# Latent tokens in halves around each norm of a two-block transformer kernel

**Profile.** How to read it: one execution, slowest core, us unless ns; L and a number is a source line. 1 busy time by engine, 2 the same in 40 slices (tenths; PEclk the granted TensorE clock), 3 DMA queues, 4 the chain that set the end, 5 groups by cost and what they waited for, 6 DMA issues and landing times.

```text
span 3204.6 us, 36987 instructions
## 1 busy us (share of the span) xinstructions
PE 3013.0 (94%) x15120; PEld 2409.7 (75%) x15120; DVE 1502.1 (47%) x2181; ACT 997.5 (31%) x1631; POOL 306.6 (10%) x395
## 2 busy tenths in 40 slices
PE   6999999998799999979999899997987999989997
PEld 5867778785588888858887578884766678778886
DVE  6548352424655554255555533336555544343333
ACT  2222222222421221235554422223364443232222
POOL 2011010102400000042330200002000000000000
PEclk9999999999899999989999999998998999999999
DMA  6324211111243443112211243322221123323331
GB/s 225 112 62 142 72 56 56 33 53 40 72 139 124 120 131 99 55 48 56 57 52 47 61 134 126 98 86 66 76 66 60 61 83 97 102 80 92 99 95 64
DMA packets 82232, 271.97 MB, mean 85 GB/s; under 512 B 11407, under 2 KB 14777, under 8 KB 81408
## 3 DMA queue, kind: packets, MB, share of 16 engines
q1 hardware_dynamic: 73296, 248.55, 25.6%
q0 software_dynamic: 7280, 16.68, 1.8%
q10 hardware_dynamic: 1488, 4.38, 0.3%
HBM read 267.36 MB, written 8.95 MB: 86 GB/s over the span
## 4 chain that ended last, share of the span: by engine, by line
PE 83%; DVE 8%; ACT 5%; issue 1%; DMA 1%; POOL 1%; ACTq 0%; DVEq 0%
PE bank L574 24%; PE bank L575 24%; PE bank L577 20%; PE bank L579 3%; PE bank L687 3%; PE bank L620 2%; PE bank L765 2%; PE bank L755 1%; DVE total L1505 1%; PE bank L661 1%; PE bank L662 1%; DVE small L1750 1%; DVE x_lat_lo L1474 1%; DVE w_lo L1418 1%; ACT w_hi L957 1%
## 5 line engine op out<-in xcount | busy, mean ns | idle before, releaser
L574 PE MATMUL bank<-x_lat_hi,w_hi 128*128 128x512 f32 x2128 | 871.9, 410 | 63.9 <-DVE x_lat_lo L1474 52.2
L575 PE MATMUL bank<-x_lat_lo,w_hi 128*128 128x512 f32 x2128 | 838.7, 394 | 0.0
L1418 DVE TENSOR_TENSOR w_lo<-w_raw,w_hi 128x1024 fp32r<-128x1024 f32 (+3 forms) x410 | 479.4, 1170 | 624.0 <-ACT w_hi L957 622.8
L577 PE MATMUL bank<-x_lat_hi,w_lo 128*128 128x512 f32 x1862 | 733.9, 394 | 0.0
L957 ACT ACTIVATE w_hi<-w_raw 128x1024 fp32r<-128x1024 f32 (+3 forms) x410 | 400.9, 979 | 518.3 <-PE bank L579 454.4
L574 PEld LDWEIGHTS bank<-x_lat_hi,w_hi 128*128 128x128 f32 x2128 | 404.4, 190 | 194.7 <-issue 82.3
L575 PEld LDWEIGHTS bank<-x_lat_lo,w_hi 128*128 128x128 f32 x2128 | 405.6, 191 | 77.2 <-issue 4.3
L577 PEld LDWEIGHTS bank<-x_lat_hi,w_lo 128*128 128x128 f32 x1862 | 354.4, 190 | 77.9
L574 PE MATMUL bank<-x_ctx_hi,w_hi 128*128 128x256 f32 x864 | 257.5, 298 | 5.2 <-DVE x_ctx_lo L1474 2.8
L575 PE MATMUL bank<-x_ctx_lo,w_hi 128*128 128x256 f32 x864 | 247.4, 286 | 0.0
L1429 DVE CUSTOM_DVE_ANT_0 dot_out<-w_raw,cond 128x1024 bf16<-128x1024 f32 x176 | 219.1, 1245 | 11.1 <-DMA w_raw<-in_ada 7.5
(11 more groups left out here) (331 smaller groups left out, 4006.2 us busy)
## 6 DMA issues: line engine op xcount, KB each, us to landing
w_raw<-in_w SPq DMA_DIRECT2D x180, 512.0 KB, 3.6
w_raw<-in_ada SPq DMA_DIRECT2D x88, 512.0 KB, 4.3
w_raw<-in_in SPq DMA_DIRECT2D x62, 512.0 KB, 3.6
w_raw<-in_ret_in SPq DMA_DIRECT2D x48, 512.0 KB, 3.6
w_raw<-in_na_qkv SPq DMA_DIRECT2D x24, 512.0 KB, 3.7
w_raw<-in_w SPq DMA_DIRECT2D x24, 384.0 KB, 3.1
w_raw<-in_ret_out SPq DMA_DIRECT2D x32, 256.0 KB, 2.6
scale_w<-in_ada_scale ACTq DMA_DIRECT2D x2, 2048.0 KB, 20.1
```

The costliest lines, as they stand in the source:

```text
L574: matmul(o, hi, x[0][:, k, :], start=k == 0, stop=False)
L575: matmul(o, hi, x[1][:, k, :], start=False, stop=False)
L577: matmul(o, lo, x[0][:, k, :], start=False, stop=False)
L1418: tensor_tensor(w_lo[:, slot, 0:n], w_raw[:, i % NRAW, 0:n], w_hi[:, slot, 0:n].bitcast(F32), ALU.subtract).then_inc(s["w_used"], 1)
```

**Timings so far.**

| what | value |
|---|---|
| median of three runs (lowest to highest) | 3205.53 us (3204.32 to 3206.91) |
| the profiled execution: its time, its span | 3205.85 us, 3204.6 us |
| mean granted TensorE clock | 0.974 |
| busy share: TensorE (PE), its weight loads, VectorE (DVE), ScalarE (ACT), POOL | 94%, 75%, 47%, 31%, 10% |
| chain that ended last, by engine | PE 83%, DVE 8%, ACT 5% |
| VectorE split of weights (w_lo), 410 instructions | 479.4 us busy |
| reciprocals and weights on the chain: DVE total, DVE w_lo | 1%, 1% of the span |

**Task.**

```python
for i in range(DEPTH):                       # DEPTH = 2; context tokens only in layer 0
    a_lat = modulate(h_lat, m_lat[0], m_lat[1])
    y_ctx, y_lat = mixer(a_ctx, a_lat)       # 0: retention, 1: neighbourhood
    h_lat = layer_norm(DEEPNORM_ALPHA * h_lat + m_lat[2] * y_lat, ln_g[i, 0], ln_b[i, 0])
    f_lat = swiglu(modulate(h_lat, m_lat[3], m_lat[4]), ffn_w13[i], ffn_w2[i])
    h_lat = layer_norm(DEEPNORM_ALPHA * h_lat + m_lat[5] * f_lat, ln_g[i, 1], ln_b[i, 1])
h = rms_norm_2(x, g_mix)                     # second block
x = x + merged @ w_out                       # merged: the three gated mixers
u = rms_norm_2(x, g_ffn) @ w_gu
x = x + (jax.nn.silu(gate) * up) @ w_down
return rms_norm_2(x, g_final)
```

**Modification.** Latent columns get two more names, halves LA and LB of 256 columns each. In the last stage before a norm the products are made for LA, LB and, where there is one, CTX as separate products in a staggered order (LB some blocks behind LA); the lags are in the diff. Each group's norm starts as background pieces once its own last product is made. In the first stage behind a norm, two or three blocks are multiplied together, feature tile by feature tile, first for LA, then LB, then CTX. The stages concerned hold, in 512-wide matmuls of before, 96, 144, 120, 144, 192 and 144 at the ends and 48, 72, 72, 72 and 72 at the beginnings. Scaling is fused into one VectorE instruction with the multiplication by the inverse root; POOL makes the residual stream behind it. For the last layer norm (ln3) the sum of squares of the RMS norm that follows it (mix) is part of the same pieces. Extra weight cells, in space that is free in those stages, hold blocks that are live longer. The output gets a buffer of its own, over x_lat, and is stored in pairs of tiles per half. The 96 scratch columns (small) move to the top of the on-chip memory. The diff, cut to its core:

```diff
-CTX, LAT = 0, 1
-TOKENS = {CTX: NCTX, LAT: NLAT}
-START = {CTX: 0, LAT: NCTX}
-COLS = {g: slice(START[g], START[g] + TOKENS[g]) for g in (CTX, LAT)}
+CTX, LAT, LA, LB = 0, 1, 2, 3
+HALF = NLAT // 2
+TOKENS = {CTX: NCTX, LAT: NLAT, LA: HALF, LB: HALF}
+START = {CTX: 0, LAT: NCTX, LA: NCTX, LB: NCTX + HALF}
+COLS = {g: slice(START[g], START[g] + TOKENS[g]) for g in TOKENS}
 BOTH, ONLY_LAT = (LAT, CTX), (LAT,)
+PARTS = {BOTH: (LA, LB, CTX), ONLY_LAT: (LA, LB)}
+WHOLE = {CTX: CTX, LAT: LAT, LA: LAT, LB: LAT}
...
+EXTRA_CELLS = {"down0": (3,), "na_out": (4, 5, 6), "down1": (), "out": (4, 5), "down2": ()}
+CELL_AFTER = {3: [("ret_out", 3, 7, 0)], 4: [("na_v", 7, 0), ("merge", 7, 2, 1)],
+              5: [("na_v", 7, 0), ("merge", 7, 2, 1)], 6: [("na_v", 7, 0)]}
+
+LATE_BLOCKS = {"ffn0": 2, "na": 3, "ffn1": 3, "dil": 3, "ffn2": 3}
+STAGE_TICKS = {"ret_out": 2, "down0": 3, "na_out": 3, "down1": 3, "out": 3, "down2": 3}
+LATE_TICKS = 9
...
+def staggered(n, groups, lags):
+
+    for step in range(n + max(lags)):
+        for g, lag in zip(groups, lags):
+            if 0 <= step - lag < n:
+                yield step - lag, g
...
+    def _staggered(self, name, key, block, kt, groups, lags, first=0):
+        self.orders[name] = [(first + i, g) for i, g in staggered(KD - first, groups, lags)]
+        self.stage_keys[name] = key
+        made = {}
+        for o, g in self.orders[name]:
+            if o not in made:
+                made[o] = self._block(*block, o, kt=kt)
+            self._product(made[o], "dve", *key, o, g)
+
...
+        self._staggered("ret_out", ("ret_out", RET_HEADS - 1), ("ret_out", RET_HEADS - 1), 4, PARTS[BOTH], (0, 2, 4))
...
+        self._ffn(0, BOTH, (0, 1, 2))
...
+        self._staggered("na_out", ("na_out",), ("na_out",), KD, PARTS[ONLY_LAT], (0, 3), NLIN)
+        self._ffn(1, ONLY_LAT, (0, 4))
...
+        self._staggered("out", ("out",), ("out_2",), KD, PARTS[ONLY_LAT], (0, 2))
+        self._ffn(2, ONLY_LAT, (0, 2))
...
+    def cell_free(self, block):
+
+        before = [self.of_block[b] for b in self.cells_before[block]]
+        after = [self.number[key] for key in CELL_AFTER.get(self.block_cells[block], ())]
+        return max([n + 1 for n in before + after if n < self.first_of[block]], default=0)
...
+        def tile_product(o, halves, kt, x, ready, k):
+            hi, lo = (t[:, k * P:(k + 1) * P] for t in halves)
+            T.wait_ge(*ready(k))
+            matmul(o, hi, x[0][:, k, :], start=k == 0, stop=False)
+            matmul(o, hi, x[1][:, k, :], start=False, stop=False)
+            if k < kt - 1:
+                matmul(o, lo, x[0][:, k, :], start=False, stop=False)
+            else:
+                matmul(o, lo, x[0][:, k, :], start=False, stop=True).then_inc(s["product"], 1)
...
+        def together(keys, x, ready, ticks):
+
+            begun = [begin_product(key) for key in keys]
+            ticked = 0
+            for k in range(KD):
+                for o, halves, kt in begun:
+                    tile_product(o, halves, kt, x, ready, k)
+                while ticked < ticks * (k + 1) // KD:
                     bg.tick()
                     ticked += 1
...
         def layer_norm(name, g):
-            n, at = TOKENS[g], NORM_AT[name, g]
+            yield
             T.wait_ge(s["total"], TOTAL_AT[name, g])
             T.wait_ge(s["constants_set"], 1)
             free(4, (s["centred"], KD * (LN_AT[name, g] + 1)))
-            matmul(banks[4][:, 0:n], ones_mean[:, :], total[g], start=True, stop=True).then_inc(s["mean"], 1)
+            matmul(banks[4][:, 0:TOKENS[g]], ones_mean[:, :], total[g], start=True, stop=True).then_inc(s["mean"], 1)
+            yield
+            yield
+            yield from square_sums(name, g)
+            if name == "ln3":
+                yield
+                yield from square_sums("mix", g)
+            for _ in range(KD // 2):
+                yield
+
+        def square_sums(name, g):
             for k in range(KD):
...
+        def stage_end(stage, key, x, ready, norm, sums=None):
+
+            before = None
+            for o, g in sched.orders[stage]:
+                product((*key, o, g), x[g], ready(g), STAGE_TICKS[stage])
+                if before and before[0] < KD - 1:
+                    square_sum(sums, before[1], before[0])
+                if sums:
+                    before = o, g
+                if o == KD - 1:
+                    norms[g] = bg.append(norm(g))
+
+        def stage_start(keys, name, groups):
+
+            for g in PARTS[groups]:
+                bg.finish(norms[g])
+                together([(*key, g) for key, of in keys if g in PARTS[of]], X[g], x_ready(name)(g), LATE_TICKS)
...
-        at_once(layer_norm("ln0", LAT))
-        bg.append(layer_norm("ln0", CTX))
         bg.append(iter(range(2)))
-        ffn(0, "ln0")
-        at_once(layer_norm("ln1", LAT))
-        bg.append(layer_norm("ln1", CTX))
+        ffn(0, "ln0", lambda g: layer_norm("ln1", g))
         neighbourhood()
-        at_once(layer_norm("ln2", LAT))
         bg.append(relative_bias())
-        ffn(1, "ln2")
-        bg.drain()
-        at_once(layer_norm("ln3", LAT))
-        mix_sums()
+        ffn(1, "ln2", lambda g: layer_norm("ln3", g))
         second_mixers()
         merge()
-        ffn(2, "ffn", "final")
+        ffn(2, "ffn", lambda g: rms_norm("final", g), "final")
+        bg.drain()
 
...
+        def take_free(made):
+
+            end = min(weights["taken"] + AHEAD, len(sched.block_item))
+            while weights["split"] < end and sched.cell_free(weights["split"]) <= made:
+                split_block()
...
+            if name == "ln3":
+                for k in range(KD):
+                    h = H[g][:, k, :]
+                    V.wait_ge(s["inverse"], NORM_AT[name, g] + 1)
+                    V.wait_ge(s["squared"], SQ_AT[name, g, k] + 1)
+                    scalar_tensor_tensor(h, h, vc("ln_g", 3 * KD + k), total[g], ALU.mult, ALU.mult).then_inc(s["ln3_scaled"], 1)
+                    if k % 2:
+                        yield
+                yield from mix_norm(g)
+                return
 
...
             def begin(k):
-                h = H[g][:, k, :]
+                scaled_free(name, g, k)
                 V.wait_ge(s["inverse"], NORM_AT[name, g] + 1)
-                tensor_tensor(h, h, total[g], ALU.mult).then_inc(s["normalised"], 1)
+                V.wait_ge(s["norm_vec"], NORM_VEC_AT[name])
+                scalar_tensor_tensor(scaled[k % 2], H[g][:, k, :], norm_vec[:, row, k:k + 1], total[g],
+                                     ALU.mult, ALU.mult).then_inc(s["ln_scaled"], 1)
...
+        def stage_end(stage, key, evict, norm):
+            for o, g in sched.orders[stage]:
+                if g == LA:
+                    take(0)
+                take_free(sched.number[(*sched.stage_keys[stage], o, g)])
+                bg.tick(STAGE_TICKS[stage])
+                evict((*key, o, g), o, g)
+                if o == KD - 1:
+                    norms[g] = bg.append(norm(g))
+
+        def stage_start(stage, groups, evict_part):
+            for _ in range(LATE_BLOCKS[stage]):
+                take(0)
+            for g in PARTS[groups]:
+                bg.finish(norms[g])
+                bg.tick(LATE_TICKS)
+                evict_part(g)
+                take_free(sched.late[stage, g])
...
+        def residual(name, g):
+
+            for k in range(KD):
                 h = H[g][:, k, :]
-                if layer is None:
-                    G.wait_ge(s["normalised"], at + k + 1)
-                    tensor_scalar(h, h, vc("ln_g", which * KD + k), vc("ln_b", which * KD + k), ALU.mult, ALU.add).then_inc(s["h_scaled"], 1)
-                elif (name, g) in H_BASE:
-                    G.wait_ge(s["ln_scaled"], LN_SCALED[name, g] + k + 1)
-                    tensor_scalar(h, h, norm_vec[:, 4, k:k + 1], norm_vec[:, 5, k:k + 1], ALU.mult, ALU.add).then_inc(s["h_scaled"], 1)
-
-            yield from one_apart(KD, begin, lambda k: None)
-
-        def ffn(layer):
...
-        for k in range(KD):
-            S.wait_ge(s["rms_scaled"], RMS_BASE["final"] + k + 1)
-            nc.sync.dma_start(out[:, k, :], tmp[:, k % 2, :]).then_inc(s[f"stored_out{k % 2}"], 16)
-        for i in range(2):
-            S.wait_ge(s[f"stored_out{i}"], 16 * (KD // 2))
+        for g in PARTS[ONLY_LAT]:
+            cols = slice((g == LB) * HALF, (g == LB) * HALF + HALF)
+            for k in range(0, KD, 2):
+                S.wait_ge(s["rms_scaled"], RMS_BASE["final", g] + k + 2)
+                nc.sync.dma_start(out[:, k:k + 2, cols], out_tiles[:, k:k + 2, cols]).then_inc(s["stored_out"], 16)
+        S.wait_ge(s["stored_out"], 16 * KD)
```

More of the change, by code:

```diff
@@ L104, in _linear, with _late @@
             self._product(b, by[g] if isinstance(by, dict) else by, *key, g)
[L106 to L112, removed]
+    def _late(self, stage, blocks, parts):
```

(130 more changed lines are left out.)

574 lines of the change are left out of this document (319 added, 255 removed).

**Estimate beforehand.** TensorE, 94% busy, was taken to bound the kernel, but with 90.9 us idle around the norms. 3205.5 - 46 (idle time) + 12 (split pairs) - 22 (clock) gave about 3150 us, range 3105 to 3188 us.

**Outcome.** Change in run time: +1.7%.

The changed kernel takes 3259.01 us (median of four runs, 3258.76 to 3259.24) against 3205.27 us before: 53.7 us more, a ratio of 1.0167 with a 95% interval of 1.0149 to 1.0185. The change was forecast to save 55 us; it costs about that.

A forecast was written before the change was run, and what follows sets the result against it.

The forecast's parts named there:

- The norms' chains do not vanish: Around the six norms: 35 us stay exposed at five inner norms, 10 us at the tail; 46 of 90.9 us idle go.
- Matmuls beside the gaps would run nearer full speed: Beside the idle gaps at the norms, matmuls that run at the low clock would speed up, saving 22 us.
- Split pairs cost 12 us: At about 1,180 split matmuls: two 256-wide ones cost 0.01 us more than one 512-wide, 12 us in all.
- A tail of 10 us: At the final norm, from issue of the last matmul to the span's end: 10 us, 19.4 us before.
- VectorE is shared by both halves: At the half norms: chains of 8 to 9 us run against their cover while both halves share VectorE.
- The way to slower: Norm pieces between evictions and weight splits hold TensorE up, 9 us per half norm, twelve: about 3257 us; slower 0.08.

**Why the prediction was wrong.**

The change normed the latent columns in halves (half A the first 256 columns, half B the others), so that half A's norm runs under half B's last products and half B's under half A's first ones. It made the kernel 53.7 us slower, 3259.0 us against 3205.3 us. The prediction was 3150 us.

**The main cause: what TensorE waits for was put behind other work in the programs of the engines that serve it, and the largest such piece has nothing to do with a norm.** With the pieces of the second block's relative bias moved twelve ticks later (a tick advances the queued background work by one piece), and nothing else, the kernel took 3233.9 us: 25.1 of the 53.7 us. The ticks that advance half B's norm beside the first products also reach the bias pieces queued behind it. Their matmuls stood in TensorE's program where the table wasn't yet loaded and held up every product behind them (gaps of 9.7 and 7.0 us), and what followed ran at the lower clock (0.70 on average over 43 us; 0.98 with the pieces later).

**The next two causes.** With the evictions of the first products (their copies out of PSUM) a little ahead and the weight splits one block further ahead as well, the time was 3226.0 us, 8.0 us less. With the pass that the change moved from VectorE to POOL (the residual stream times the inverse root) also cut to 4 of its 256 columns, it was 3215.1 us, another 10.9 us. This pass follows VectorE's tiles one by one, so it runs beside the tiles of the same half: at the second norm VectorE makes half B's tiles from 1437.0 to 1448.7 us and POOL starts its eight passes over them from 1437.5 to 1448.7 us. The low part of a tile (what is left of it beside its rounded high part) took 0.73 us on average beside POOL and 0.48 us without; with the pass cut, the mean over the layer norms' tiles fell from 0.68 to 0.52 us. That POOL also hands over its other work sooner was not separated from this. What then remains above the kernel before is 9.5 us, and it was not isolated. In that last kernel TensorE still stands 41.6 us in the six gaps in front of half B and the context, where the changed kernel has 55.1 us. The dearer narrow matmuls are worth 15 us by their issue distances (0.120 us twice against 0.227 us, 1,176 times), the tail gives 9.7 us back, so the halved chains themselves would come out at a few us either way; that is a sum, not a run.

Step by step:

- *The norms' chains do not vanish, 35 us stay exposed at the five inner norms and 10 us at the tail, so 46 us of idle time go.* The step that failed. TensorE's idle time rose by 51.9 us. What the step looked at did fall, and by more than forecast: the waits for normed latent tiles from 52.2 to 15.0 us, those for the sums behind mean and squares from 34.1 to 26.3 us, the idle end of the kernel from 16.6 to 8.0 us, 53.6 us in all. But it counted only the data chain of each half against its cover and put at nothing what other waits would grow in its place: for evictions of the first products from 0.4 to some 56 us, for the low parts of weights from 13.8 to 49.3 us, for the bias tables from none to 16.7 us, some 108 us in all (each gap is counted by what ended it, so part of a chain can hide in these); with a small rest that makes the 51.9 us. It left out that VectorE and ScalarE work through one list each: the eviction of half B's last product stands behind tiles of half A, those of half A's first products behind half B's tiles, weight splits behind half A's tiles, and the context's norm, which ran under the first latent products, comes third. At the second norm the changed kernel gains 26 us on the one before between the end of the last stage and half A's first products, and gives that back at half B and the context (gaps of 8.8 and 8.1 us; 12.1 and 12.6 us at the first norm). That the order alone is to blame for these is not shown: with two pieces fewer ahead of the evictions the kernel gained 10.8 us, and at the third norm the gap was then ended by half B's own tile.
- *Matmuls beside the gaps would run nearer full speed, 22 us.* The other way: the mean granted clock fell from 0.974 to 0.967 as the idle time grew. With the two bias gaps gone it was 0.973.
- *Split pairs cost 12 us.* Right in kind, 15 us by the medians; no run measures it alone.
- *A tail of 10 us.* Right: 9.7 us against 19.4 us.
- *VectorE is shared by both halves.* Said, and not priced. Halving a tile doesn't halve its time: centring (taking the mean off) takes 0.41 us for 256 columns and 0.68 us for 512. The Trainium skill, on the page "VectorE: DVE Perf Modes", section "The TRN2 errata", says that a fixed cost is paid for each instruction and gives (N+151)/0.96 ns for a float32 tensor_tensor; by that, as an estimate, 0.42 and 0.69 us, which these traces bear out.
- *The way to slower: "a piece that waits holds TensorE up under products that ran freely", 3257 us.* This is what happened, but that the time came within 2 us is luck: the price in it, 9 us for each of twelve half norms, is not what made it up. Nearly half came from one stage, and from pieces that belong to no norm.

**What to carry to other kernels.**

When work is cut into pieces to overlap, write down for each engine the order of its whole list, not only the data chain: every eviction, weight split and load that the bottleneck engine needs must stand ahead of the pieces that merely fill time. Look too at what is queued behind the pieces, since ticks that were counted for one purpose advance the next thing in the queue, and a wait for a load inside the bottleneck's own program stops everything. A stage that hides one chain perfectly can lose it again at the next hand-over, so follow the difference between two traces point by point and not only at its end.

**What was not expected of the hardware.**

VectorE instructions with two inputs in on-chip memory can slow down beside POOL, and it depends on what POOL does. In the changed kernel the low part of a latent tile (256 columns, inputs tmp and x_lat_hi) took 0.48 us with no POOL instruction beside it and 0.73 us on average with one, at most 0.96 us. Beside a POOL instruction with two inputs (a product or a sum of two tiles) it took 0.90 us on average (23 tiles), beside a POOL pass with one input alone 0.48 us (15 tiles). There POOL itself was held up: at the fourth norm its one-input pass took 0.65 us beside such VectorE instructions and 0.47 us otherwise. Centring, which reads one input from PSUM, took 0.41 us either way, and the reciprocal, with one input, 1.75 us either way. One input is not always safe: the scaling of a 128x512 tile at the start of the kernel took 0.69 us on average beside POOL (7 tiles) and 0.54 us for the one tile without. The Trainium skill, on the page "SBUF — State Buffer", section "SBUF: two separate sides", says that VectorE and GpSimd share a port pair under an exclusive lock, among others when a VectorE instruction with two SBUF inputs meets a GpSimd one that reads SBUF; the traces agree in that, on either side, instructions like these suffer. Whether the loser is blocked for the whole instruction, as the page has it, no run here isolates.
